# Parameter copies on another engine, earlier weight sums and another order of VectorE's steps in the first units of a SwiGLU

**Profile.** How to read it: one execution, slowest core, us unless ns; L and a number is a source line. 1 busy time by engine, 2 the same in 40 slices (tenths; PEclk the granted TensorE clock), 3 DMA queues, 4 the chain that set the end, 5 groups by cost and what they waited for, 6 DMA issues and landing times.

```text
span 1044.7 us, 21275 instructions
## 1 busy us (share of the span) xinstructions
PE 1031.5 (99%) x8592; PEld 1026.5 (98%) x8592; DVE 711.8 (68%) x1144; ACT 482.5 (46%) x735; POOL 460.4 (44%) x358
## 2 busy tenths in 40 slices
PE   8999999999999999999999999999999999999997
PEld 7999999999999999999999999999999999999997
DVE  6987977898755845822524325789888788977276
ACT  3665535645554452332332324456653565456335
POOL 4333444344348354844553546332425433443530
PEclk9999999999999999999999999999999999999999
DMA  8133343334327210532342334203333332432502
GB/s 256 52 102 102 102 121 87 103 97 122 112 83 195 82 40 13 156 103 85 87 117 67 113 89 127 67 14 102 91 112 102 102 116 77 132 101 82 144 20 82
DMA packets 195829, 103.32 MB, mean 99 GB/s; under 512 B 5188, under 2 KB 194260, under 8 KB 195725
## 3 DMA queue, kind: packets, MB, share of 16 engines
q1 hardware_dynamic: 195651, 101.86, 33.9%
q10 hardware_dynamic: 82, 0.12, 0.1%
HBM read 99.74 MB, written 2.48 MB: 98 GB/s over the span
## 4 chain that ended last, share of the span: by engine, by line
PE 93%; DVE 3%; issue 1%; DMA 1%; ACT 0%; SPq 0%; POOL 0%; DVEq 0%; ACTq 0%; POOLq 0%
PE ps L1641 19%; PE ps L1642 19%; PE ps L1643 19%; PE ps L1664 10%; PE ps L1661 10%; PE ps L1662 10%; PE ps L1710 2%; PE ps L1717 1%; PE ps L1711 1%; PE ps L1785 1%; DMA xrow<-in_x_prompt_dram 1%; PE ps L1764 1%; PE ps L2123 0%; DVE xl L1087 0%; DMA raw<-in_ffn_wg_dram 0%
## 5 line engine op out<-in xcount | busy, mean ns | idle before, releaser
L672 POOL TENSOR_TENSOR wl<-raw,wh 128x512 fp32r<-128x512 f32 (+1 forms) x168 | 223.9, 1362 | 328.7 <-DVE raw L1147 313.0
L719 ACT ACTIVATE wh<-raw 128x1024 fp32r<-128x1024 f32 (+4 forms) x183 | 210.4, 1154 | 175.0 <-DMA raw<-in_ffn_wg_dram 57.8
L1642 PE MATMUL ps<-form_lo,wh 128*128 128x260 f32 x640 | 181.5, 284 | 0.0
L1643 PE MATMUL ps<-form_hi,wl 128*128 128x260 f32 x640 | 181.3, 283 | 0.0
L1641 PE MATMUL ps<-form_hi,wh 128*128 128x260 f32 x640 | 181.3, 283 | 0.0
L1661 PE MATMUL ps<-xh,wh 128*128 128x260 f32 x640 | 166.9, 282 | 0.0
L1662 PE MATMUL ps<-xl,wh 128*128 128x260 f32 x640 | 166.5, 282 | 0.0
L1641 PE MATMUL ps<-xh,wh 128*128 128x260 f32 x536 | 152.1, 284 | 2.8 <-POOL wl L672 2.1
L1642 PE MATMUL ps<-xl,wh 128*128 128x260 f32 x536 | 151.8, 283 | 0.0
L1643 PE MATMUL ps<-xh,wl 128*128 128x260 f32 x536 | 151.5, 283 | 0.0
L659 POOL TENSOR_TENSOR wl<-raw,wh 128x512 fp32r<-128x512 f32 x63 | 88.0, 1396 | 138.9 <-ACT wh L719 138.8
(11 more groups left out here) (288 smaller groups left out, 2478.5 us busy)
## 6 DMA issues: line engine op xcount, KB each, us to landing
raw<-in_ffn_wg_dram SPq DMA_DIRECT2D x80, 256.0 KB, 3.3
raw<-in_w_in_dram SPq DMA_DIRECT2D x40, 512.0 KB, 4.0
b<-in_ffn_wu_dram SPq DMA_DIRECT2D x40, 256.0 KB, 3.4
raw<-in_ffn_wu_dram SPq DMA_DIRECT2D x40, 256.0 KB, 3.0
raw<-in_ffn_wd_dram SPq DMA_DIRECT2D x16, 512.0 KB, 5.5
raw<-in_ffn_wd_dram SPq DMA_DIRECT2D x24, 256.0 KB, 3.5
raw<-in_ffn_wd_dram SPq DMA_DIRECT2D x24, 192.0 KB, 2.9
raw<-in_w_out_dram SPq DMA_DIRECT2D x7, 512.0 KB, 3.8
```

Of the source, the lines that this page charges most:

```text
L672: nc.gpsimd.tensor_tensor(slots(wl_slot, s, p), slots(raw_slot, s, p), slots(wh_slot, s, p).bitcast(F32), ALU.subtract).then_inc(lo_ready, 1)
L719: return nc.scalar.activation(out, in_, ACT.Copy)
L1642: mm(out, hi, vl, start=False, stop=False, skip_group_check=more)
L1643: ins = mm(out, lo, vh, start=False, stop=n == count, skip_group_check=more)
```

**Old kernel.**

- median of 3 runs: 1047.24 us (1045.09 to 1050.14)
- the profiled execution: 1046.54 us, span 1044.7 us, granted clock 0.993
- busy share: PE, DVE, ACT, POOL: 99%, 68%, 46%, 44%
- unit 1 to unit 2, first SwiGLU: last matmul of unit 1 at 47.19, first of unit 2 at 49.53 us
- unit 1 to unit 2, second SwiGLU: first matmul of unit 2 at 715.10, Q4 of unit 1 at 718.87 us
- `last_sum(2)` on VectorE: starts at 47.38 and at 712.66 us
- `up_second(1)` on VectorE (L1247): starts at 52.98 and at 718.32 us
- a VectorE step on 128x260: starts 0.33 to 0.34 us apart
- copies of the parameters on VectorE: 29.47 to 30.48 us
- VectorE idle before `form_sums`, second SwiGLU: 1.74 us

**Task.**

```python
def swiglu(x, wg, wu, wd):
    hid = jax.nn.silu(jnp.einsum('btd,df->btf', x, wg)) * jnp.einsum('btd,df->btf', x, wu)
    return jnp.einsum('btf,fd->btd', hid, wd)

x = layer_norm(ALPHA * x + 0.5 * swiglu(x, ffn1_wg, ffn1_wu, ffn1_wd), ln1_g, ln1_b)
# ... gated convolution and pooling, projection, second norm ...
x = layer_norm(ALPHA * x + 0.5 * swiglu(x, ffn2_wg, ffn2_wu, ffn2_wd), ln3_g, ln3_b)
```

**Patch.** The three copies of parameters out of PSUM go from VectorE to ScalarE. GpSimd begins the rest of B11 of unit 3 when `weight_sums(3)` is done instead of when `last_sum(3)` is. On VectorE, `t_two(2)` and `last_sum(2)` move ahead of the first unit's steps; in the second SwiGLU `weight_sums(2)` and `t_two(2)` stand ahead of the wait for the norm. The first unit's steps are in another order, with `hid_opened(0)` at their head and `hid_opened(1)` behind `rest_thirteen(2)`, and in the second unit `mid_rests` of tile 1 stands behind `last_sum(3)`.

```diff
--- before.py
+++ after.py
@@ -666,8 +666,13 @@
             def split_unit(n, p):
                 pool.wait_ge(hi_ready, hi_no[n, p])
 
-                pool.wait_ge(t4_made, unit_no(n, p))
+                if p == 3:
+                    pool.wait_ge(t13_made, unit_no(n, p))
+                else:
+                    pool.wait_ge(t4_made, unit_no(n, p))
                 for name in ("B11", "B21", "B22"):
+                    if name == "B21":
+                        pool.wait_ge(t4_made, unit_no(n, p))
                     s = slot[n, name, p]
                     nc.gpsimd.tensor_tensor(slots(wl_slot, s, p), slots(raw_slot, s, p),
                                             slots(wh_slot, s, p).bitcast(F32), ALU.subtract).then_inc(lo_ready, 1)
@@ -780,6 +785,13 @@
                     nc.scalar.activation(square, x32[:, m, :], ACT.Square).then_inc(s.squared, 1)
                 else:
                     nc.scalar.activation(half(square, h), half(x32[:, t, :], h), ACT.Square).then_inc(s.squared, 1)
+
+            def parameters():
+                act.wait_ge(cols_made, K + 2)
+                copy(par[:], ps[:, 7, 0:10 * K]).then_inc(cols_read, 1)
+                copy(conv_state[:].rearrange("p k b s -> p (k b s)"),
+                     ps[:, 7, 128:128 + K * NS * CS]).then_inc(cols_read, 1)
+                copy(pool_state[:].rearrange("p g b s -> p (g b s)"), ps[:, 6, 0:G * NS * PS]).then_inc(cols_read, 1)
 
             def ffn_steps(n):
                 s = ffn[n]
@@ -867,6 +879,7 @@
 
                 round_form(n, 0)
                 if n == 0:
+                    parameters()
                     round_thirteen(n, 1)
                 gate_opened(0)
                 round_form(n, 1)
@@ -1106,12 +1119,6 @@
             x_rest(7)
 
 
-            def parameters():
-                dve.wait_ge(cols_made, K + 2)
-                read.on(copy(par[:], ps[:, 7, 0:10 * K]))
-                read.on(copy(conv_state[:].rearrange("p k b s -> p (k b s)"), ps[:, 7, 128:128 + K * NS * CS]))
-                read.on(copy(pool_state[:].rearrange("p g b s -> p (g b s)"), ps[:, 6, 0:G * NS * PS]))
-
             def weight_sums(n, p):
 
                 b11, b22 = slot[n, "B11", p], slot[n, "B22", p]
@@ -1287,16 +1294,18 @@
                         mid_rest(f - 1)
                     mid_rest(f)
 
+
                 def first_unit():
-                    t_two(n, 2)
+                    hid_opened(0)
+                    mid_sums(0, 1)
+                    hid_rest(0, 1)
                     rest_thirteen(n, 2)
-                    last_sum(n, 2)
-                    for f in range(2):
-                        mid_sums(f, (1, 3)[f])
-                        hid_rest(f, (1, 3)[f])
+                    hid_opened(1)
+                    rest_twenty_four(n, 2)
+                    mid_sums(1, 3)
+                    hid_rest(1, 3)
                     gate_first(1)
                     up_first(1)
-                    rest_twenty_four(n, 2)
 
 
                 def up_after_up(p):
@@ -1304,11 +1313,13 @@
                     up_second(p - 1)
                     if p < NU:
                         weight_sums(n, p + 1)
-                    if f in MID_NO and f % 2 == 0:
+                    if p > 2 and f in MID_NO and f % 2 == 0:
                         mid_rests(f - 1)
                     if p < NU:
                         t_two(n, p + 1)
                         last_sum(n, p + 1)
+                    if p == 2:
+                        mid_rests(f - 1)
                     hid_pair(p - 1)
                     if p < NU:
                         rest_thirteen(n, p + 1)
@@ -1380,10 +1391,11 @@
                         up_after_up(p)
 
                 if n == 1:
+                    weight_sums(n, 2)
+                    t_two(n, 2)
                     dve.wait_ge(norm[1].biased, 8)
                 form_sums(n)
                 if n == 0:
-                    parameters()
                     weight_sums(n, 1)
                     t_two(n, 1)
                     last_sum(n, 1)
@@ -1393,11 +1405,12 @@
                 form_rest(n, 1)
                 if n == 0:
                     rest_twenty_four(n, 1)
-                weight_sums(n, 2)
+                if n == 0:
+                    weight_sums(n, 2)
+                    t_two(n, 2)
                 form_rest(n, 2)
                 form_rest(n, 3)
-                hid_opened(0)
-                hid_opened(1)
+                last_sum(n, 2)
                 for p in range(1, NU + 1):
                     unit_steps(p)
                 up_second(NU)
```

**Estimate beforehand.** TensorE, busy for 99% of the span, was taken to bound the kernel. Losses of 3.8 us in the second SwiGLU and 2.1 us in the first summed to about +5.9 us, giving 1053.0 us, range 1048.5 to 1056.0.

**Effect.** Slower: a run takes 0.85% more time than it did.

The changed kernel took 1055.41 us (median of 6, 1053.04 to 1056.38) and the kernel before 1045.62 us beside it (median of 6, 1044.06 to 1050.14): ratio 1.0085, 95% interval 1.0063 to 1.0106. It is slower by 9.8 us between the medians. In the profiled execution the span is 1051.2 us at a granted clock of 0.992; the other five have 0.988.

The account below looks back on a forecast made before the run.

Parts of the forecast that it names:

- The first wait goes: First SwiGLU, before unit 2: TensorE's 2.06 us wait for GpSimd's weights goes; `last_sum(2)` ends near 44.6 instead of 48.0.
- Q4 is held instead: Unit one's Q4 waits for a later `up_second(1)`: 0.7 us later in the first SwiGLU, 2.6 us lost in the second.
- The chain from ScalarE's copy of `even` to the end of `up_second(1)`: Second SwiGLU: steps of VectorE and ScalarE counted from 713.35 to about 721.4, where Q4 had started at 718.87.
- The clock's share: Slow clock behind TensorE's stops at Q4: 1.4 us in the first SwiGLU, about 1.2 us in the second.
- the slow stretch before the change: First SwiGLU of the kernel before: granted clock 0.66 in the five microseconds after the wait, worth about 1.7 us.
- +5.9 us: Whole kernel: predicted loss, 3.8 us in the second SwiGLU plus 2.1 us in the first.
- The other side: If VectorE's waits for ScalarE are shorter and Q4 isn't held: about 1042.5 us; no separate chance given.
- both old losses: TensorE's losses before the change: 2.06 us plus slow clock in the first SwiGLU, under 1 us in the second.

Follow-up runs that it names:

- another profile of the same kernel: The changed kernel run once more, unedited: 1053.14 us against 1046.06 us of the kernel before, ratio 1.0066; the profiled execution took 1054.24 us.

**Why the prediction was right on the cause and short on the size.**

The main cause of the loss: VectorE's new order of the first unit brings `up_second(1)` late, and TensorE, which is busy for 99% of the span, stands still before product Q4 of unit 1, which needs that step, for 4.30 us in the first SwiGLU and 3.37 us in the second, where it had stood for 2.06 us (before unit 2, another product) and 0.73 us. With the new order alone in the kernel before, the time was 1054.49 us against 1046.06 us; with the old order put back in the changed kernel it was 1045.65 us.

- **The first wait goes: right.** It was said that with the parameter copies on ScalarE and `last_sum(2)` earlier, GpSimd has B11 ready before TensorE wants it. `last_sum(2)` started at 43.84 instead of 47.38 us, and unit 2 began at 47.16 us without a wait, where it had begun at 49.53 us. (B11 is the first block of unit 2's weights.) With the new order alone and the copies left on VectorE this wait was gone too, but TensorE came to unit 2 about 5 us later in that profile, so the share of the copies stays open.
- **Q4 is held instead: right.** It was said that a late `hid_opened(1)` holds ScalarE, and ScalarE's rounding of T2 and T4 holds `rest_twenty_four(2)`, which stands ahead of `up_second(1)` on VectorE. VectorE stood idle for 1.62 us before it in both SwiGLUs. With `hid_opened(1)` moved up, and nothing else, this idle time was gone and the kernel took 4.0 us less. The chain from ScalarE's copy of `even` to the end of `up_second(1)` was summed to 8.0 us (713.35 to about 721.4), and it took 8.0 us (715.48 to 723.48). In the first SwiGLU the end was put near 54.7 us, and it came at 54.36 us; Q4 itself came 0.46 us later than before (54.51 instead of 54.05 us), where 0.7 us had been said.
- **A strict order makes it a chain.** ScalarE had been idle for 3.10 and 2.57 us before it could round tile 1, with T2 and T4 ready and waiting behind that instruction. The Trainium skill, page "PSUM — Partial Sum Buffer", section "Engine vs sequencer instructions", calls the queues of ScalarE and VectorE strict FIFO; the trace agrees.
- **The clock's share: mis-sized.** The sum had 1.4 us for the low clock behind the stop in the first SwiGLU and 1.2 us in the second. By the starts of the matmuls, 0.216 us apart instead of 0.12 us, 3.4 us at half clock cost about 1.5 us: that behind each stop in the first profile, and about 2.5 us behind the second stop in another profile of the same kernel. (The 1.7 us that the prediction gave for the slow stretch before the change is 1.5 us by this count.) So its +5.9 us stand against +6.4 us in the first profile: 2.1 us in the first SwiGLU, as said, since a smaller delay of Q4 and a dearer clock cancel, and 4.2 us in the second, where 3.8 us had been said.
- **The medians moved by more than the trace explains.** They moved by 9.8 us in the first comparison and 7.1 us in the second. Over 38 executions of the kernel before and 10 of the changed one, the mean span grew from 1043.8 to 1052.4 us, by 8.7 us. In both profiles of the changed kernel the stops are 4.9 us longer than in the profile before, which leaves 3.8 us, and one more slow stretch is 1.5 to 2.5 us of it. The rest is most likely low clock in other places, around the second norm and behind the last, where it differs between executions of one kernel; that the change makes it more frequent there isn't shown.
- **Some luck in the time itself.** The forecast of 1053.0 us was built on 1047.24 us, the median of three executions. With more of them the kernel before has medians of 1045.0 to 1046.1 us, and +5.9 us on 1045.62 us is 1051.5 us, 3.9 us under the 1055.41 us measured.
- **The other side was nearer than it said, but not for free.** It was said that both old losses go if Q4 isn't held, for 1042.5 us. With the old order in the changed kernel Q4 was held for 0.62 us in the first SwiGLU and not at all in the second, and yet the time only equalled before's (ratio 0.9995). The first loss had shrunk and not gone: unit 2 waited 1.26 us for VectorE's rest of tile 0, where it had waited 2.06 us for GpSimd. And new waits of 0.95 and 1.52 us stood before Q5 of unit 3. The prediction had no term for the two changes of the second unit (GpSimd's earlier start on unit 3 and the later place of tile 1's rests); in the changed kernel their cost is hidden, since VectorE itself has to wait for TensorE there. With GpSimd's start alone undone the two waits were 0.46 us each. With both undone they were gone (the one before unit 2 was 1.73 us) and the kernel took 1043.38 us against 1044.97 us (ratio 0.9992, 0.9978 to 1.0007), a gain that isn't separated from none.

What stays open: why the low clock behind a stop lasts 3.4 us in one execution and about 6.9 us in another (a part of it in the stop), and why it is low in other places in some executions only. No run was made for that.

**What to carry to other kernels.**

When a step is moved up so that one wait closes, look at once for the next product that can wait, and follow its chain through every engine: a step that is moved down on VectorE holds all that stands behind its consumer in ScalarE's program, and part of that may be VectorE's own next input. Put the step that frees a saturated TensorE's next bank ahead of steps whose results it needs later. A stop of TensorE is to be priced with the low clock behind it, which here was worth 1.5 to 2.5 us on a stop of 3.4 us.

**What the runs showed of the hardware.**

- **A VectorE step with both inputs in SBUF can be held by up to about 1.1 us while GpSimd works, whatever the step's size.** The rest of `xh` on 128x260 took 0.42 us with GpSimd idle and 1.51 us beside it; the last weight sum on 128x512 took 0.69 us and up to 1.80 us, a rest on 128x1024 1.22 and up to 2.31 us: 1.09 to 1.11 us more at most. Steps with an operand in PSUM kept their 0.41 us beside GpSimd. The Trainium skill, page "GPSIMD Engine Reference", section "Key points", says that GpSimd shares its SBUF interfaces with VectorE and that VectorE's instructions with two SBUF inputs contend; the traces agree and put the numbers on it. The order of the starts fits a wait for the other engine's instruction and not a slower step. In the changed kernel with VectorE's old order, the weight sum (L1154) starts 0.66 us behind a GpSimd instruction that ends at 53.65 us, and ends 0.54 us behind that; `mid_lo` starts ahead of GpSimd's next instruction and keeps the 0.96 us that it takes with GpSimd idle; the rest of `xh` behind it takes 1.51 us:

```profile
53.01 1.18 DVE L1154 TENSOR_TENSOR raw<-raw 128x512 f32<-128x512 f32 x1
54.12 0.96 DVE L1236 TENSOR_TENSOR mid_lo<-mid,mid_hi 128x780 fp32r<-128x780 f32 x1
55.00 1.51 DVE L1238 TENSOR_TENSOR xl<-even,xh 128x260 fp32r<-128x260 f32 x1
```

```profile
52.35 1.30 POOL L677 TENSOR_TENSOR wl<-raw,wh 128x512 fp32r<-128x512 f32 x1 [3.33 <-DVE ps L1136]
54.27 3.38 POOL L677 TENSOR_TENSOR wl<-raw,wh 128x512 fp32r<-128x512 f32 x2 [0.62 <-DVE raw L1154]
```

GpSimd is held too: its three rests took 3.76 us in the kernel before and 4.77 us in the changed one, beside `rest_thirteen(2)`. So an engine off the critical path that starts earlier can delay one that is on it.

- **Matmuls start 0.12 us apart at full clock and 0.216 us apart in the stretches behind a stop, which are at the lower level, 1.2 instead of 2.4 GHz.** The page "TensorE: Matmul & The Clock Gate" of the Trainium skill, section "What's actually happening", calls the throttled state the default, which activity releases; the rows here show the clock fall during or after stops of 2.06, 3.37 and 4.30 us and rise again while TensorE works. In the kernels with VectorE's old order, with several stops of 0.46 to 1.73 us, it stayed at full clock in both SwiGLUs' first units.
- **The granted clock varies between executions of one kernel and carries much of the spread.** The kernel before had mean clocks of 0.990 to 0.998, with spans of 1047.5 us at 0.990 and 1042.1 us at 0.996. Two profiles of the changed kernel have equal stops, and yet spans of 1051.2 and 1052.3 us. A difference of 2 us between kernels of this length is better read from the waits in the traces than from medians.
